# Summing a head's squares over its four channel tiles: four accumulating products with ones on TensorE in place of a row sum on VectorE

**Trace summary.** How to read it: one execution, slowest core, us unless ns; L and a number is a source line. 1 busy time by engine, 2 the same in 40 slices (tenths; PEclk the granted TensorE clock), 3 DMA queues, 4 the chain that set the end, 5 groups by cost and what they waited for, 6 DMA issues and landing times.

```text
span 4539.7 us, 50687 instructions
## 1 busy us (share of the span) xinstructions
PE 4406.3 (97%) x20466; PEld 3690.6 (81%) x20466; DVE 2653.2 (58%) x4333; ACT 555.3 (12%) x1398; POOL 995.1 (22%) x755
## 2 busy tenths in 40 slices
PE   8999999999999999999999899999799999999997
PEld 7888888888777676667776679989799998999996
DVE  4334510016688787766665688775676754555555
ACT  1111110001211111110000010010243300000000
POOL 1000000000022213024443332333333322132221
PEclk9999999999999999999999999999899999999998
DMA  4444444454479779779999789999999999999997
GB/s 167 134 142 141 169 151 149 154 204 176 151 273 367 295 279 381 236 290 397 387 389 399 318 325 359 392 369 405 375 381 382 383 384 385 388 400 423 422 424 272
DMA packets 269932, 1387.06 MB, mean 306 GB/s; under 512 B 46977, under 2 KB 53377, under 8 KB 141586
## 3 DMA queue, kind: packets, MB, share of 16 engines
q1 hardware_dynamic: 170098, 663.77, 39.9%
q0 software_dynamic: 99600, 720.05, 39.5%
HBM read 1341.95 MB, written 40.29 MB: 304 GB/s over the span
## 4 chain that ended last, share of the span: by engine, by line
PE 64%; DMA 21%; DVE 10%; issue 4%; POOL 1%; ACT 0%; POOLq 0%; DVEq 0%; SPq 0%; ACTq 0%
PE ps L426 39%; PE ps L781 11%; DMA RING<-in_peer_v,X 6%; DMA RING<-in_peer_u,X 5%; PE ps L601 5%; DMA RING<-in_peer_v,table 5%; DMA RING<-in_peer_u,table 4%; DVE CUR L1022 3%; DVE RING L1014 3%; PE ps L668 2%; PE pm L489 1%; PE ps L792 1%; POOL RING L2134 1%; PE ps L551 1%; DMA BIG<-in_peer_v,table 1%
## 5 line engine op out<-in xcount | busy, mean ns | idle before, releaser
L426 PE MATMUL ps<-X,BIG 128*128 128x320 f32 (+1 forms) x5632 | 1407.5, 412 | 4.2 <-DVE X L1507 4.2
L426 PEld LDWEIGHTS ps<-X,BIG 128*128 128x128 f32 x5632 | 1075.7, 192 | 319.4 <-issue 17.6
L1022 DVE SCALAR_TENSOR_TENSOR CUR<-RING,wexp,CUR 128x2048 f32<-128x2048 f32 x304 | 714.7, 2351 | 357.9 <-DMA RING<-in_peer_v,table 211.9
L781 PE MATMUL ps<-X,RA 128*128 128x240 f32 x4096 | 846.8, 367 | 13.4 <-ACT BIG L2001 10.1
L1014 DVE CUSTOM_DVE_ANT_0 RING<-RING,CUR 128x2048 f32<-128x2048 f32 x286 | 652.7, 2291 | 320.1 <-DMA RING<-in_peer_u,table 201.7
L781 PEld LDWEIGHTS ps<-X,RA 128*128 128x128 f32 x4096 | 774.4, 191 | 69.3 <-ACT BIG L2001 12.2
L2134 POOL DMA_INDIRECT RING<-in_peer_v,table x224 | 328.5, 1467 | 890.4 <-DVE CUR L1022 724.3
L426 PE MATMUL ps<-BIG 128*128 128x256 f32 (+1 forms) x2048 | 503.7, 407 | 12.7 <-DVE BIG L1493 10.5
L2134 POOL DMA_INDIRECT RING<-in_peer_u,table x222 | 341.1, 1536 | 793.7 <-DVE hidden L1014 501.9
L426 PEld LDWEIGHTS ps<-BIG 128*128 128x128 f32 x2048 | 389.5, 191 | 122.3 <-DVE BIG L1493 12.0
L801 PE MATMUL pm<-BIG,RA 128*128 128x240 f32 x1568 | 334.0, 366 | 2.0 <-DVE BIG L1552 1.3
(11 more groups left out here) (326 smaller groups left out, 3372.8 us busy)
## 6 DMA issues: line engine op xcount, KB each, us to landing
BIG<-in_w_in_b SPq DMA_DIRECT2D x128, 1024.0 KB, 5.8
RA<-in_uT SPq DMA_DIRECT2D x256, 512.0 KB, 7.9
RA<-in_peer_v SPq DMA_DIRECT2D x146, 512.0 KB, 11.8
BIG<-in_peer_v SPq DMA_DIRECT2D x110, 512.0 KB, 12.3
BIG<-in_w_gb_b SPq DMA_DIRECT2D x32, 1024.0 KB, 5.5
BIG<-in_w_ga_b SPq DMA_DIRECT2D x32, 1024.0 KB, 5.2
BIG<-in_w_gla_o_b SPq DMA_DIRECT2D x32, 1024.0 KB, 7.2
BIG<-in_w_mix_b SPq DMA_DIRECT2D x32, 1024.0 KB, 7.5
```

Source lines behind the costliest of these rows:

```text
L426: last = pe.matmul(bank[:, 0:n], w(k, j * P, P), src[:, k, 0:n], start=(k == 0), stop=(k == kt - 1))
L781: last = pe.matmul(bank[:, 0:ND], half_slot[slot_of[m]][:, k % 8, :], h2T[1][:, k, 0:ND], start=(k == 0), stop=(k == KT - 1))
L1022: row_used.on(dve.scalar_tensor_tensor(out=cur[0:n, :], in0=row, scalar=wexp[0:n, par, k:k + 1], in1=cur[0:n, :], op0=ALU.mult, op1=ALU.ad ...
```

**Timings so far.**

- measured time, median of three: 4534.34 us
- the profiled execution's own time: 4541.38 us
- its span: 4539.7 us
- TensorE matmul busy: 4406.3 us (97%)
- VectorE busy: 2653.2 us (58%)
- ScalarE busy: 555.3 us (12%)
- GpSimd busy: 995.1 us (22%)
- chain that ended last, by engine: PE 64%, DMA 21%, DVE 10%, issue 4%

**Task.**

```python
o, gla_new = _gla_recurrence(q, k, v, lg, gla_state)
o = o * lax.rsqrt(jnp.mean(o * o, axis=-1, keepdims=True) + EPS)
o = (o.reshape(bsz, seq, GLA_VAL) * gla_norm_g.astype(jnp.float32)).astype(x.dtype) * jax.nn.silu(zr)
b_out = o @ w_gla_o
```

**Change tried.** The row sum on VectorE and its wait for the squares go away. TensorE waits for the squares itself and multiplies each of the four tiles with ones, adding in the same PSUM bank. There are four heads in two groups, eight such sums in all. The scaling and root after them are as they were.

```diff
             def finish_sums(g, h):
-                column_sums(rms[g], N[g], "ms", g, h)
+                pe.wait_ge(*osq_ready.at(g, h))
+                bank = banks.take(pe, "ms", g, h)
+                for e in range(4):
+                    last = pe.matmul(bank[:, 0:N[g]], ones, sq[g][:, e, :], start=(e == 0), stop=(e == 3))
+                ps_done.on(last, "ms", g, h)
...
-            def head_sums(g, h):
-                dve.wait_ge(*osq_ready.at(g, h))
-                row_sums(rms[g], sq[g], "ms", g, h)
-
...
                     spare((h, "q1"), 4.8)
-                if h:
-                    head_sums(g, h - 1)
                 if g:
                     spare((h, "kq"), 19.2 if h else 28.8)
...
             def gates(g):
-                head_sums(g, HEADS - 1)
                 if g:
```

**Forecast.** The prediction took TensorE to set the pace: 24 products add 5.8 us, 1 to 2 us is given back, so the end moves some 4 us, 4534 + 4 = 4538 us, between 4525 and 4552, with 0.85 for within 0.5%.

**After the run.** Change in run time: +0.26%.

The changed kernel took 4547.5 us, the median of 22 runs, against 4533.87 us for the kernel before in 22 runs beside it. The ratio of the two sets of runs is 1.0026 with a 95% interval of 1.0018 to 1.0033, so by the ratio it is slower by 11.8 us (8 to 15 us); the medians are 13.6 us apart. The profiled execution has a span of 4549.7 us against 4539.7 us.

The account below looks back on a forecast made before the run.

Parts of the forecast that it names:

- TensorE sets the pace there: In the first 2300 us TensorE waits little: its three largest waits are 10.3, 8.8 and 7.1 us, none for head sums.
- VectorE's row sums were off the path: At the eight head sums, VectorE had slack; taking off some 17 us there mostly turns into waiting for gathered rows.
- The sign that held: No product of line 454 is listed among TensorE's waits, so VectorE's row sum was always ready before TensorE came to it.
- the loss is carried to the end: Expert products and gathered rows after the trunk start some 4 us later, otherwise unchanged, so the end moves by about that.
- the price of a product: 24 added TensorE products in the head sums: 0.216 us each for 256 columns, 0.269 us for 320, 5.8 us in all.
- what is given back: Part of TensorE's 10.3 us wait in group 1 for VectorE's masked keys, which come earlier; 1 to 2 us allowed.
- the slower case: Three heads of group 1 each meet another wait like the 7.1 us for a loaded state: 4561 us.

**Why the prediction was right in direction and put the cost at half.**

**What decided the outcome: 24 products more on the engine that sets the pace, at 0.43 or 0.54 us each.** A product of 256 columns takes 27.63 / 64 = 0.432 us and one of 320 columns 17.23 / 32 = 0.538 us in a stretch of them. Twelve of each are 11.6 us. The kernel became 11.8 us slower by the ratio of the runs (8 to 15 us; the medians are 13.6 us apart). With the 24 products added and the row sums kept on VectorE, the kernel took 4544.65 us, 9.5 us over the kernel before (5 to 15 us), and its trace shows 1.29 us more per head in the first group, as that of the changed kernel does. With the row sums taken away and no products added, it took 4534.53 us, not to be told from the kernel before (0.9986 to 1.0009 of it).

**Right: TensorE sets the pace there, and VectorE's row sums were off the path.** The sign that held was that no product of a head's sums stood among TensorE's waits. The row sums had ended before TensorE came to them, so 16 us less work on VectorE bought nothing that could be measured.

**Right: the loss is carried to the end.** In the profiled executions the trunk grew by 11.1 us and the last gather on the chain moved by 10.2 us, 11.5 us when the earlier beginning of that execution (1.27 us) is added. With sixteen products for each sum in place of four, 120 more than before the change, the kernel took 4594.43 us, by the ratio 54 us over the kernel before (44 to 64 us); in its profiled execution the trunk was 55.4 us longer, where the products' own price is 58.2 us. So what comes later takes up little or nothing of a longer trunk; the interval leaves some microseconds open.

**Wrong: the price of a product.** The prediction took 0.216 and 0.269 us per product, 5.8 us in all, by dividing a stretch of the chain by its count of matmuls. That count is of records in the trace, and here a float32 product leaves two. The stretch of 64 records in 17.23 us is the projection of one weight in the gates, and that is 2 x 16 = 32 products in the source. The line that served twelve column sums of one product each had 24 records. Either comparison would have doubled the term: 4534 + 11.6 less 1 to 2 us, some 4544 us in place of 4538. The price also stood in the chain of the kernel before, right behind that same stretch, where a single column sum of 320 columns is two records and 0.54 us:

```profile
1959.56 0.54 PE ps L454 x2
1960.10 17.23 PE ps L426 x64
```

The Trainium skill, in "FP8 and Floating Point Precision" under "TensorE Precision Notes", counts four passes through the array for true float32. This trace is in line with that: in the first group the granted clock was 1.00, the level of 2.4 GHz, and 0.432 us at that level are some 1037 periods, 4.05 for each of 256 columns. That one pass takes one period for each column is not shown by any run here. The row of the kernel before, from the view of stretches of time (granted clock is the third number from the end):

```profile
30.00:583.00 553.00, 551.57 (x2728) 483.19 (x2726) 241.12 (x590) 102.91 (x185) 0.00 (x0) 1.00 0.43 145
```

**Luck: that the time fell in the range.** The range of 4525 to 4552 us reached 18 us above the kernel before, three times the 5.8 us that the prediction put on the products. So it held a cost twice as large, and the measured 4547.5 us lies in its upper part. It held by its width and not by the sum.

**Small: what is given back.** The prediction allowed 1 to 2 us because VectorE would make the masked keys earlier. That wait of TensorE fell from 10.3 to 9.0 us, while a wait for a loaded state rose from 7.1 to 8.6 us in the same profiled executions, so nothing is left of it. With the row sums away and no products added the masked keys came earlier still, with a wait of 4.7 us, and the wait for loaded states rose to 11.2 us; the trunk up to the second group's gates was not shorter but 1.7 us longer. The shift in the second group was 9.85 - 3.90 = 5.95 us, where twelve products of 320 columns are 6.5 us. One profiled execution of each kernel does not tell a microsecond or two from chance.

**Not met: the slower case.** The prediction's slow case of 4561 us needed a new wait of 7.1 us in each of three heads. The trace has one such wait, of 8.6 us where it had been 7.1 us.

**What to carry to other kernels.**

Here work moved from an engine with slack to the one that sets the pace. It was paid there almost in full, 11.1 us of trunk for 11.6 us of products, and the 16 us that it freed on the other engine gained nothing that could be measured. So ask first which waits of the pacing engine are for the work that is to be freed; here there were none. Before a pace is taken from a stretch of the trace, count the instructions of the source for that stretch: a count of records is not a count of operations. To price an added operation, look for the same operation already in the trace, with the number of times the source calls it: the 0.54 us of one column sum stood there before the change.

**What the runs showed of the hardware.**

A float32 product of a 128 x 128 matrix with 256 columns left two matmul records of some 379 ns, and fifteen such products took 6.47 us, 0.431 us each, at the granted clock 1.00. The time of one record is thus neither the price nor the pace of a product. Accumulating four products in one PSUM bank showed no cost beyond their pace: three more of them, in the same bank, cost 1.29 us, which is 0.430 us each.
